# Windowed attention by chunk, its steps set between halves of the q groups, and twelve unused products after the last group

## The chip, the cores and the metric

The program runs on the 8 NeuronCores of one Trainium2 chip, the same program on each, with no traffic between them. Cores 0 to 3 are one die and cores 4 to 7 the other. Time is device microseconds (us) of the slowest core, from the median of several executions; lower is better. Each core has TensorE (PE) for products, VectorE (DVE), ScalarE (ACT), GpSimd (POOL) and SyncE (SP), which issues nearly all DMAs.

## The reference

One inference step of a two-layer encoder, all in float32. Only layer 1's attention is touched by the change:

```python
# layer 0: x = x + mLSTM(rmsnorm(x));  x = x + swiglu(rmsnorm(x))
# shared K/V of the result: rmsnorm, one projection, rotary on K (4 heads of 64)
# layer 1, prompt streams: 16 query heads of 64, 4 per K/V head
q = rope((xn @ w_q).reshape(B, S, 16, 64), META + arange(S))      # chunks of 64 tokens
kb, vb = band(k_real), band(v_real)        # a chunk sees itself and the chunk before it (128 keys)
s_meta = einsum(q, k_meta) * scale         # and 16 pinned meta keys
s_loc  = einsum(q, kb) * scale             # masked where there is no chunk before
p = softmax(concat([s_meta, s_loc, sink])) # a learned sink per head, dropped after the softmax
out = (p_meta @ v_meta + p_loc @ vb) @ w_o
# sample streams: 16 new tokens against 16 meta keys, 64 cached keys and the 16 new ones
x = x + out;  x = x + swiglu(rmsnorm(x));  y = rmsnorm(x)
```

## The kernel before

Each core owns 128 prompt tokens and one sample stream. It works on 224 columns (N0): 16 meta tokens, a halo of 64 tokens before its own, its own 128, and 16 sample tokens. In layer 1 only the last 144 (N1 = 128 + 16) are computed. Activations lie with features on the 128 partitions and tokens along the columns.

**Weights.** Every weight tile is 128x1024 float32 (512 KB). SP streams the tiles in one fixed order into `raw` (4 slots). ACT rounds a tile into `ring_hi` (fp32r), DVE writes the rest into `ring_lo` (6 ring slots); `split_to` is this pair of steps, and tiles are split up to five ahead (AHEAD). A product is then taken as hi x (hi, lo) and lo x hi, by `wide`: one product of 288 columns and one of 144 in layer 1. A *group* is 8 such pairs over one tile, into one of four PSUM banks. Its last product increments `used`, which frees the ring slot.

**Order of the work.** Everything is written out by hand, each engine has its own program, and semaphores tie them. Around the change the stream is: down projection of layer 0, 2 `kk` tiles (keys), 2 `vv` tiles (values), 8 `q1` tiles (queries), 8 `o1` tiles (output projection), then 44 `gu1` and 22 `dn1` tiles of layer 1's feed-forward.

**A q group i** gives two heads (features u = 0 and 1). Then: ACT takes the first half out of PSUM (`rope_first`), DVE adds the second (`rope_halves`), PE swaps halves of heads by a product with a permutation (`swap_halves`, L1030), DVE multiplies by the sine (`rope_sine`, L1539) and POOL by the cosine and adds (L713, L719).

**An attention item** is one q tile (items 0 to 7) or the sample stream (8); the order is 0 to 6, 8, 7 (`STEPS`). Its steps are `scores` on PE, `maxima` on DVE, `exponentials` on ACT, `sums` on DVE, `normalise` on POOL (DVE for the last ones), `probs_t` on PE (transposes), `probs_out` on ACT, `values` on PE, `attn_round` on ACT and `attn_low` on DVE, which leaves the item in `xb`, the input of the output projection. `scores` of a prompt item are, for each head, a mask product of 2 rows by 208 columns (L1050) and a key product of 64 rows by 208 columns (L1051): each of 128 queries meets all 208 keys, and the mask removes those outside its window. Iteration i of the loop on PE is: q group i, `swap_halves` of i-1, `values` of i-4, `scores` of i-2, `probs_t` of i-3; after group 7 five more iterations have no group.

**After the attention** PE waits for all nine items, then does the 8 `o1` groups. Per group DVE adds both halves to the residual `h` (L1468, L1471), ACT and DVE round the new column block into `xa` (`x_round`, `x_low`), and DVE and ACT split one more tile. The first `gu1` group takes `xa` block by block as these come (`x_lo[6]`).

## Time and profile before

| | |
|---|---|
| Median of 3 runs | 646.92 us (643.65 to 647.43) |
| The profiled execution | 647.89 us, span 646.1 us on core 4 |
| Spans of the 8 cores | 640.8, 637.6, 636.6, 640.6, 646.1, 645.0, 640.9, 635.5 us |
| Mean granted clock, cores 0 to 7 | 0.964, 0.969, 0.972, 0.964, 0.970, 0.971, 0.967, 0.977 |
| Busy on core 4: PE, DVE, ACT, POOL | 603.6, 444.8, 360.0, 71.4 us |

The span is first to last instruction of a core. A clock of 1 is 2.4 GHz, one of 0.5 is 1.2 GHz. All rows quoted later are of core 4, the slowest, unless they say another.

### The profile page before, as it was taken

Reading aid. Unit: us, or ns where it says so; the run is one execution under the profiler, and the core shown is the slowest. Engines: PE = TensorE matmul, PEld = TensorE weight load, DVE = VectorE, ACT = ScalarE, POOL = GpSimd, SP = SyncE. Lnnn points to the kernel's source line nnn. Section 1 sums busy time; section 2 is a strip of 40 time slices with the busy share of each in tenths; the row PEclk is TensorE's granted clock in tenths of the full one; section 3 lists DMA queues with packets and bytes.
Section 4 is the critical chain, followed back from the end, with each engine's and each line's share of the span. In section 5 each row is a group of like instructions: output and inputs, shape, how many; then the busy total and the mean of one; then the engine's idle time right before and its main releaser. Section 6 shows DMA issues by size and latency. Waiting matters only on the chain.

```text
span 646.1 us, 10444 instructions; the slowest of 8 cores (635.5 to 646.1 us)
## 1 busy us (share of the span) xinstructions
PE 603.6 (93%) x3973; PEld 552.1 (85%) x3973; DVE 444.8 (69%) x834; ACT 360.0 (56%) x695; POOL 71.4 (11%) x88
## 2 busy tenths in 40 slices
PE   2899999999998999999999999899889999988995
PEld 2799988887876798999999999887579998987995
DVE  4672898734446785879986677766528788887674
ACT  3456654543243474667765565665437766666563
POOL 0040000500002330000000111143003000000121
PEclk9999999999998999999999999999669999999898
DMA  5887248423420189777867567753108787877881
GB/s 148 244 276 230 98 137 253 129 87 112 131 66 0 59 198 182 226 226 223 239 212 220 153 207 224 200 165 117 46 27 249 207 245 227 252 226 229 233 251 42
DMA packets 31450, 113.04 MB, mean 175 GB/s; under 512 B 3528, under 2 KB 3992, under 8 KB 31400
## 3 DMA queue, kind: packets, MB, share of 16 engines
q1 hardware_dynamic: 31256, 111.84, 59.1%
q8 instruction: 32, 0.52, 0.4%
q10 hardware_dynamic: 144, 0.53, 0.3%
q14 instruction: 18, 0.15, 0.1%
HBM read 110.25 MB, written 2.33 MB: 174 GB/s over the span
## 4 chain that ended last, share of the span: by engine, by line
PE 66%; DMA 13%; DVE 13%; ACT 3%; issue 3%; SPq 1%; POOL 0%; DVEq 0%; ACTq 0%
PE psum L793 27%; PE psum L794 12%; DMA raw<-in_weights 11%; PE psum L745 6%; PE psum L746 6%; PE psum L747 6%; DVE ring_lo L1147 6%; PE psum L1051 1%; DMA raw<-in_xt 1%; PE psum L1070 1%; PE psum L1050 1%; DMA raw<-in_xm 1%; DVE hid L1244 1%; DVE hid L1506 1%; ACT ring_hi L386 1%
## 5 line engine op out<-in xcount | busy, mean ns | idle before, releaser
L386 ACT ACTIVATE ring_hi<-raw 128x1024 fp32r<-128x1024 f32 x193 | 201.7, 1055 | 125.4 <-DMA raw<-in_weights 80.4
L1147 DVE TENSOR_TENSOR ring_lo<-raw,ring_hi 128x1024 fp32r<-128x1024 f32 x193 | 235.1, 1228 | 46.0 <-ACT ring_hi L386 45.9
L793 PE MATMUL psum<-xa,ring_hi 128*128 128x448 f32 (+1 forms) x864 | 247.6, 361 | 8.5 <-DVE hid L1244 4.7
L794 PE MATMUL psum<-xa,ring_lo 128*128 128x224 f32 (+1 forms) x864 | 214.6, 248 | 0.0
L793 PEld LDWEIGHTS psum<-xa,ring_hi 128*128 128x128 f32 x864 | 162.2, 188 | 18.6 <-DVE hid L1244 6.2
L794 PEld LDWEIGHTS psum<-xa,ring_lo 128*128 128x128 f32 x864 | 165.3, 191 | 0.0
L793 PE MATMUL psum<-hid_hl,ring_hi 128*128 128x448 f32 (+1 forms) x352 | 102.2, 365 | 2.8 <-DVE hid_hl L1514 2.2
L794 PE MATMUL psum<-hid_hl,ring_lo 128*128 128x224 f32 (+1 forms) x352 | 88.2, 251 | 0.0
L793 PEld LDWEIGHTS psum<-hid_hl,ring_hi 128*128 128x128 f32 x352 | 68.2, 194 | 6.2 <-DVE hid_hl L1514 2.6
L794 PEld LDWEIGHTS psum<-hid_hl,ring_lo 128*128 128x128 f32 x352 | 69.3, 197 | 0.0
L745 PE MATMUL psum<-wk_hi,ring_hi 128*128 128x264 f32 x112 | 33.9, 303 | 14.3 <-DVE wk_lo L1179 11.0
L1244 DVE TENSOR_TENSOR gate_n<-gate_n,psum 128x224 f32<-128x224 f32 (+1 forms) x60 | 20.6, 343 | 38.2 <-ACT gate_n L455 37.9
L793 PE MATMUL psum<-xb,ring_hi 128*128 128x448 f32 (+1 forms) x144 | 43.8, 377 | 1.6 <-DVE xb L1152 0.7
L674 POOL TENSOR_TENSOR square_sum<-square_sum,squares 128x224 f32<-128x224 f32 (+1 forms) x30 | 33.8, 1128 | 79.2 <-ACT squares L395 78.3
L455 ACT ACTIVATE gate_n<-psum 128x224 f32<-128x224 f32 (+1 forms) x60 | 18.8, 313 | 37.1 <-PE psum L794 37.1
L794 PE MATMUL psum<-xb,ring_lo 128*128 128x224 f32 (+1 forms) x144 | 36.9, 256 | 0.0
L672 POOL COPY square_sum<-squares 128x224 f32<-128x224 f32 (+1 forms) x5 | 3.4, 689 | 292.6 <-ACT squares L395 292.6
L745 PEld LDWEIGHTS psum<-wk_hi,ring_hi 128*128 128x128 f32 x112 | 22.7, 203 | 15.0 <-issue 10.9
L746 PE MATMUL psum<-wk_lo,ring_hi 128*128 128x264 f32 x112 | 33.3, 297 | 0.0
L747 PE MATMUL psum<-wk_hi,ring_lo 128*128 128x264 f32 x112 | 33.3, 297 | 0.0
L793 PEld LDWEIGHTS psum<-xb,ring_hi 128*128 128x128 f32 x144 | 28.6, 198 | 4.0 <-DVE xb L1152 1.4
L794 PEld LDWEIGHTS psum<-xb,ring_lo 128*128 128x128 f32 x144 | 29.1, 202 | 0.0
...
## 6 DMA issues: line engine op xcount, KB each, us to landing
...
```

The lines of the kernel that those rows point to most:

```text
L386: act.activation(hi, x, ACT.Copy).then_inc(w_hi, 1)
L455: act.activation(dst, psum[:, bank, 0:N0 - c0], ACT.Copy).then_inc(first_d, 1)
L674: pool.tensor_tensor(acc[:, c0:N0], acc[:, c0:N0], sq[:, j % 2, c0:N0], ALU.add).then_inc(sum_done, 1)
L745: pe.matmul(out, wh, xh, start=first, stop=False)
L746: pe.matmul(out, wh, xl, start=False, stop=False)
L747: return pe.matmul(out, wl, xh, start=False, stop=last)
L793: pe.matmul(out[:, 0:2 * n], hi, x[:, k, :, c0:N0], start=first, stop=False)
L794: return pe.matmul(out[:, 0:n], lo, x[:, k, 0, c0:N0], start=False, stop=last)
L1050: pe.matmul(out, row_hi[:], mask_hi[:], start=True, stop=False)
L1051: m = pe.matmul(out, q1[r, z, 0:OWN], k1[r, b, 0:KEYS], start=False, stop=True)
L1147: dve.tensor_tensor(lo, x, hi.bitcast(F32), ALU.subtract).then_inc(w_lo, 1)
L1244: dve.tensor_tensor(dst, dst, psum[:, bank, n:2 * n], ALU.add).then_inc(done, 1)
```

## The change

**Scores.** The 128 queries of an item are cut in their two chunks c, and both heads of the q tile lie in one block-diagonal operand `q_diag` (two 64x64 blocks, the rest zero), so that one key product of 128 rows by 144 columns (two chunks and the meta keys) gives 64 queries of both heads. One product of 34 rows by 292 columns (L1119 of the new program) writes the sink and the mask of the first core ahead of it. Two key products (L1121) take the place of two mask and two key products. The sink is now a column of the scores, so its separate exponential, two small DVE steps and a sum are gone.

**Values.** The meta keys' part is a product of its own (32 rows, L1152), and each chunk has one (L1155): six products in place of four. Values and keys are laid out by chunk; the `vv` products take 128 and 96 tokens in place of twice 112. One of the two swaps of the keys is set between the two `vv` tiles.

**Order.** On PE each q group is cut in two halves of 4 pairs. Between them stand `swap_halves` of s-1 and `values` of s-3; behind the second half stand `scores` of s-1 and `probs_t` of s-2. So scores follow their group one group sooner. The two adds of a rotated q tile are shared between POOL and DVE (`add_q`). ACT loads the exponential table early (`warm`).

**After the last group.** Twelve products of 448 columns, whose result nobody reads, stand at four places (`keep_clock`). The first four `o1` groups do 7 of their 8 pairs ahead of the last item; `values(8)` stands behind the first; then come the four last pairs, each of which increments `used`.

**Elsewhere.** During layer 0's feed-forward POOL clears four tensors and copies the sink rows; SP has two more small loads, and four output DMAs in place of two (0.60 MB in place of 0.46 MB).

```diff
+    def add_q(engine, i, u, done):
+        n, rows, g = N_KK + i, slice(64 * u, 64 * u + 64), i % GROUP
+        own = lambda x: x[rows, n % 2, 0:OWN].rearrange("p (c t) -> p c t", c=2)
+        engine.tensor_tensor(qb[rows, i % 4, :, 64 * u:64 * u + 64], own(ra), own(rb), ALU.add)
+        engine.tensor_tensor(qsb[rows, i // GROUP, 64 * u + TS * g:64 * u + TS * g + TS], ra[rows, n % 2, OWN:N1], rb[rows, n % 2, OWN:N1],
+                             ALU.add).then_inc(done, 1)
...
+            act.wait_ge(rst, 6)
+            act.wait_ge(used, AT["vv", 1] + 1)
+            act.activation(v1[:, 0, :], psum[:, G_VV % 4, 0:256], ACT.Copy, scale=rstdc[:, 0:1]).then_inc(v1_act, 1)
+            split_to(up_to(AT["vv", 1] + AHEAD))
+            act.wait_ge(v1_act, 1)
+            act.activation(v1[64:P, 1, :], v1[64:P, 0, :], ACT.Copy).then_inc(v1_act, 1)
+            act.wait_ge(v1_dve, 2)
+            act.activation(vm[64:VBN, :], vs[64:VBN, :], ACT.Copy, scale=field("meta_rows")[64:VBN, :]).then_inc(v1_act, 1)
+            rope_first(N_KK, G_Q1, OWN0, (used, AT["q1", 0] + 1), -SCORE_SCALE)
+            split_to(up_to(AT["q1", 0] + AHEAD))
+            for i in range(1, N_Q1):
+                rope_first(N_KK + i, G_Q1 + i, OWN0, (used, AT["q1", i] + 1), -SCORE_SCALE)
+                split_to(up_to(AT["q1", i] + AHEAD))
+                exponentials(i - 1)
+                if i >= 2:
+                    probs_out(i - 2)
+                    attn_round(i - 2)
+            probs_out(6)
+            exponentials(7)
+            exponentials(8)
+            attn_round(6)
+            probs_out(7)
+            probs_out(8)
+            attn_round(7)
+            attn_round(8)
...
+            pool.wait_ge(rope_cos, N_KK)
+            pool.wait_ge(ev, G_VV)
+            for src, dst in ((slice(OWN0, OWN0 + CHUNK), kb[:, :, 1, CHUNK:LOCAL]), (slice(OWN0 + CHUNK, SMP0), kb[:, :, 1, 0:CHUNK]),
+                             (slice(SMP0, N0), ks[:, :, CKEYS:])):
+                pool.tensor_tensor(dst, ra[:, :, src], rb[:, :, src], ALU.add).then_inc(k_add, 1)
+            for i in range(N_Q1):
+                rope_cosine(N_KK + i, OWN0)
+                if i:
+                    pool.wait_ge(rcp, i)
+                    normalise(pool, i - 1, nrm)
+                pool.wait_ge(rope_cos, N_KK + i + 1)
+                pool.wait_ge(ev, G_Q1 + i + 1)
+                if i >= 4:
+                    pool.wait_ge(scd, i - 3)
+                add_q(pool, i, 0, q_low)
...
+                swap_halves(b, 5 + b, 0, N0)
+            def q_bank(i):
+                if i == 0:
+                    pe.wait_ge(rope_sum, N_KK)
+                elif i == 2:
...
+            def q_half(i, b):
+                hi, lo = blocks(AT["q1", i], P)
+                if b == 0:
+                    q_bank(i)
+                    ready(AT["q1", i])
+                for k in range(4 * b, 4 * b + 4):
+                    if i == 0:
+                        pe.wait_ge(x_lo[4], k + 1)
+                    m = wide(psum[:, (G_Q1 + i) % 4, :], hi[:, k, :], lo[:, k, :], xa, k, OWN0, k == 0, k == KD - 1)
+                if b == 1:
+                    m.then_inc(used, 1)
...
+                z, x = ITEMS[n], scored(n)
+                if n == 0:
+                    pe.wait_ge(att_c, 4)
+                    pe.wait_ge(k_add, 5)
+                if n >= 2:
+                    pe.wait_ge(smd, 2 * (n - 1))
+                i = z if z < 8 else N_Q1 - 1
+                pe.wait_ge(q_low, i + 1)
+                pe.wait_ge(q_high, i + 1)
                 if z < 8:
-                    b = z // GROUP
-                    if n == 0:
-                        pe.wait_ge(att_c, 3)
-                    pe.wait_ge(rpe, N_KK + z + 1)
-                    for u in range(2):
-                        r, out = slice(64 * u, 64 * u + 64), psum[:, bank + u, 0:KEYS]
-                        pe.matmul(out, row_hi[:], mask_hi[:], start=True, stop=False)
-                        m = pe.matmul(out, q1[r, z, 0:OWN], k1[r, b, 0:KEYS], start=False, stop=True)
+                    pe.matmul(psum[:, score_bank(n), 0:ROWS_M], srow[0:LO_ROW + 2, z, :], mrow[0:LO_ROW + 2, :], start=True, stop=True)
+                    for c in range(2):
+                        m = pe.matmul(x[:, c, 1:], qb[:, z % 4, c, :], kb[:, z // GROUP, c, :], start=False, stop=True,
+                                      skip_group_check=True)
...
             def probs_t(n):
-                z = STEPS[n]
-                pe.wait_ge(*((nrm, n + 1) if n < NORM_DVE else (nrm_late, n - NORM_DVE + 1)))
+                pe.wait_ge(*((nrm, n + 1) if n < LATE else (nrm_late, n - LATE + 1)))
...
+                for o, c0, w in ((0, 1, LOCAL), (256, PKEYS + 1 - 32, 32)) if ITEMS[n] < 8 else ((0, 1, CKEYS), (256, 1 + CKEYS, TS)):
+                    for c in range(2):
+                        m = pe.transpose(psum[0:w, 6, o + P * c:o + P * c + P], sm[:, n % 2, c, c0:c0 + w], ident)
                 m.then_inc(ptd, 1)
...
             def values(n):
-                z = STEPS[n]
+                z, p = ITEMS[n], pt[:, n % 2, :]
                 pe.wait_ge(pte, 2 * n + 2)
...
-                if z < 8:
-                    for u in range(2):
+                for u in range(2):
+                    out = psum[64 * u:64 * u + 64, 7, 0:P]
+                    if z < 8:
                         kv = 2 * (z // GROUP) + u
-                        out, vs = psum[64 * u:64 * u + 64, 7, 0:OWN], slice(64 * kv, 64 * kv + 64)
-                        pe.matmul(out, vt1[0:HT, 0, vs], pt[0:HT, n % 2, P * u:P * u + P], start=True, stop=False)
-                        m = pe.matmul(out, vt1[0:KEYS - HT, 1, vs], pt[0:KEYS - HT, n % 2, 256 + P * u:256 + P * u + P], start=False,
-                                      stop=True)
-                else:
-                    for kv in range(KVH):
-                        b, u = kv // 2, kv % 2
-                        out, vs = psum[64 * u:64 * u + 64, 7, 64 * b:64 * b + 64], slice(64 * kv, 64 * kv + 64)
-                        pe.matmul(out, vc[0:CKEYS, vs], pts[0:CKEYS, 64 * kv:64 * kv + 64], start=True, stop=False)
-                        m = pe.matmul(out, vt1[SMP_ROW:HT, 1, vs], pts[SMP_ROW:HT, 256 + 64 * kv:256 + 64 * kv + 64], start=False,
-                                      stop=True)
+                        hs = slice(64 * kv, 64 * kv + 64)
+                        pe.matmul(out, vm[64:96, hs], p[64:96, 256:512].rearrange("p (c u q) -> p c u q", c=2, u=2)[:, :, u, :],
+                                  start=True, stop=True)
+                        for c in range(2):
+                            m = pe.matmul(out[:, 64 * c:64 * c + 64], v1[:, c, hs], p[:, P * c + 64 * u:P * c + 64 * u + 64], start=False,
+                                          stop=True, skip_group_check=True)
...
-            for i in range(N_ATT):
-                if i < N_Q1:
-                    group(G_Q1 + i, AT["q1", i], xa, 4 if i == 0 else None, OWN0)
-                if 0 <= i - 1 < N_Q1:
-                    swap_halves(N_KK + i - 1, (G_Q1 + i - 1) % 4, 2 * N1, N1)
-                if at_step(i - 4):
-                    values(i - 4)
-                for n in abreast(i - 2)[0:1]:
-                    scores(n)
-                if at_step(i - 3):
-                    probs_t(i - 3)
-                for n in abreast(i - 2)[1:]:
-                    scores(n)
...
+            for s in range(N_Q1):
+                q_half(s, 0)
+                if s:
+                    swap_halves(N_KK + s - 1, (G_Q1 + s - 1) % 4, 2 * N1, N1)
+                if s >= 3:
+                    values(s - 3)
+                q_half(s, 1)
+                if s:
+                    scores(s - 1)
+                if s >= 2:
+                    probs_t(s - 2)
+            def keep_clock(n):
+                for _ in range(n):
+                    pe.matmul(psum[:, (G_Q1 + 6) % 4, 0:2 * N0], xa[:, 0, 0, 0:P], xa[:, 0, :, :], start=True, stop=True)
+            swap_halves(N_KK + 7, (G_Q1 + 7) % 4, 2 * N1, N1)
+            values(5)
+            pe.wait_ge(ev, G_Q1 + 7)
+            keep_clock(4)
+            probs_t(6)
+            scores(7)
+            scores(8)
+            values(6)
+            keep_clock(4)
+            probs_t(7)
+            keep_clock(1)
+            probs_t(8)
+            values(7)
+            keep_clock(3)
+            def o_part(j, ks_):
+                hi, lo = blocks(AT["o1", j], P)
+                for k in ks_:
+                    m = wide(psum[:, (G_O1 + j) % 4, :], hi[:, k, :], lo[:, k, :], xb, k, OWN0, k == 0, k == KD - 1)
+                return m
+            pe.wait_ge(x_lo[5], N_ITEM - 1)
+            for j in range(4):
+                bank_free(G_O1 + j)
+                ready(AT["o1", j])
+                o_part(j, range(KD - 1))
                 if j == 0:
-                    pe.wait_ge(x_lo[5], 9)
+                    values(8)
+            pe.wait_ge(x_lo[5], N_ITEM)
+            for j in range(4):
+                o_part(j, (KD - 1,)).then_inc(used, 1)
+            for j in range(4, N_O1):
...
+            for i in range(N_Q1):
+                rope_halves(N_KK + i, G_Q1 + i, OWN0, -SCORE_SCALE)
+                if i:
+                    maxima(i - 1)
+                split_to(up_to(AT["q1", i] + AHEAD))
+                if i:
+                    sums(i - 1)
+                rope_sine(N_KK + i, (G_Q1 + i) % 4, 2 * N1, OWN0)
+                dve.wait_ge(ev, G_Q1 + i + 1)
+                dve.wait_ge(rope_cos, N_KK + i + 1)
+                if i >= 4:
+                    dve.wait_ge(scd, i - 3)
+                add_q(dve, i, 1, q_high)
+                if i >= 2:
+                    attn_low(i - 2)
+            for n in (7, 8):
+                maxima(n)
+            for n in (7, 8):
+                sums(n)
+                dve.wait_ge(rcp, n + 1)
+                normalise(dve, n, nrm_late)
+            attn_low(6)
+            attn_low(7)
+            attn_low(8)
```

PE in the middle of the q stage, one iteration of before, between two q groups (row tiles of the stationary operand aside, the form at the end is columns of the stationary by columns streamed; L1030 swap, L1086 and L1087 values, L1050 mask, L1051 keys, L1070 transposes; dots are left out where a second head repeats its rows):

```order
L1030 MATMUL psum<-rope_t,small 128x144 [waits rope_sum]
L1086 MATMUL psum<-probs_t,v_tm 64x128 [waits x_lo5,probs_t_ev]
L1087 MATMUL psum<-probs_t,v_tm 64x128
...
L1050 MATMUL psum<-mask_hi,row_hi 128x208 [waits rope_e,exp_sink]
L1051 MATMUL psum<-k_t,q_t 128x208
...
L1070 MATMUL psum<-small,probs_b 112x128 [waits probs_t_ev,normed]
```

The same iteration of the changed program; behind L1155 stand the same three values of the other head and then half a q group (L840, L841):

```order
L1067 MATMUL psum<-rope_t,small 128x144 [waits rope_sum]
L1152 MATMUL psum<-probs_t,v_meta 64x128 [waits x_lo5,probs_t_ev]
L1155 MATMUL psum<-probs_t,v_chunks 64x64 x2
...
L1119 MATMUL psum<-mask_rows,sink_rows 128x292 [waits q_high_half,q_low_half,exp_probs]
L1121 MATMUL psum<-k_chunks,q_diag 128x144 x2
L1137 MATMUL psum<-small,probs_b 128x128 [waits probs_t_ev,normed]
...
L1137 MATMUL psum<-small,probs_b 32x128 x2
```

The values moved ahead of half a group, the scores behind it; six value products stand for four, and three score products for four. The second place is PE after the last q group of the changed program, from the last transposes of items 8 and 7 to the first `o1` pair (L1161 and L1162 are the values of the sample item, L1179 the unused products):

```order
L1179 MATMUL psum<-xa 128x448 x4
L1137 MATMUL psum<-small,probs_b 80x128 [waits probs_t_ev,normed_late]
...
L1179 MATMUL psum<-xa 128x448
L1137 MATMUL psum<-small,probs_b 128x128 [waits probs_t_ev,normed_late]
...
L1161 MATMUL psum<-probs_t,v_cache 64x64 [waits x_lo5,probs_t_ev]
L1162 MATMUL psum<-probs_t,v_sample 64x64
...
L1179 MATMUL psum<-xa 128x448 x3
L840 MATMUL psum<-xb,ring_hi 128x288 [waits w_lo,ev,x_lo5]
```

In before, `values` of item 7 stand between its transposes and the first `o1` pair; now they stand behind seven pairs of `o1`.

## Rows read from the trace of the kernel before

**Rows 1.** The page's slices: granted TensorE clock in tenths, 40 equal slices

```profile
PEclk9999999999998999999999999999669999999898
```

**Rows 2.** Span and mean granted clock of the slowest core

```profile
core 4: 646.1 us, clock 0.970
```

**Rows 3.** Core 4 by windows: length, busy PE, PEld, DVE, ACT, POOL, clock, DMA

```profile
420.30:450.20 29.90, 29.90 (x210) 25.08 (x211) 19.30 (x50) 17.84 (x51) 11.85 (x19) 1.00 0.43 138
450.20:475.60 25.40, 20.79 (x120) 13.53 (x118) 10.28 (x37) 10.46 (x43) 3.14 (x5) 0.63 0.13 42
475.60:480.60 5.00, 4.95 (x22) 4.95 (x23) 0.97 (x3) 0.95 (x3) 0.00 (x0) 0.50 0.00 0
520.00:600.00 80.00, 72.67 (x553) 70.09 (x553) 65.23 (x126) 51.27 (x106) 0.00 (x0) 0.98 0.81 240
```

**Rows 4.** Core 4 by windows where the clock falls

```profile
454.00:456.00 2.00, 1.51 (x12) 0.91 (x12) 1.82 (x5) 1.26 (x7) 0.43 (x1) 1.00 0.00 0
456.00:458.00 2.00, 1.98 (x8) 1.12 (x7) 0.95 (x4) 0.00 (x0) 0.90 (x2) 0.68 0.75 262
```

**Rows 5.** Timeline of PE, start of the q stage (start, length, operation, idle before)

```profile
418.11 0.92 PE L1030 MATMUL psum<-rope_t,small 128*128 128x224 f32 x4
420.28 0.40 PE L793 MATMUL psum<-xa,ring_hi 128*128 128x288 f32 x1 [1.25 <-DVE rope_b L1539]
```

**Rows 6.** Timeline of PE, the last q group and behind it, full clock

```profile
448.19 0.38 PE L793 MATMUL psum<-xa,ring_hi 128*128 128x288 f32 x1
...
450.20 0.45 PE L1030 MATMUL psum<-rope_t,small 128*128 128x144 f32 x2
450.58 0.45 PE L1086 MATMUL psum<-probs_t,v_tm 112*64 112x128 f32 x4
...
451.18 0.36 PE L1050 MATMUL psum<-mask_hi,row_hi 2*128 2x208 f32 x1
451.47 0.62 PE L1051 MATMUL psum<-k_t,q_t 64*128 64x208 f32 x2
...
452.85 0.65 PE L1070 MATMUL psum<-small,probs_b 128*112 128x128 f32 x4
453.34 0.41 PE L1030 MATMUL psum<-rope_t,small 128*128 128x144 f32 x2
```

**Rows 7.** Timeline of PE, the waits before the output projection

```profile
454.24 0.45 PE L1086 MATMUL psum<-probs_t,v_tm 112*64 112x128 f32 x4 [0.49 <-ACT probs_t L632]
...
468.74 0.48 PE L1093 MATMUL psum<-probs_s_t,v_cache 80*64 80x64 f32 x2 [0.86 <-ACT probs_s_t L635]
469.15 0.47 PE L1094 MATMUL psum<-probs_s_t,v_tm 16*64 16x64 f32 x2
...
475.65 0.61 PE L793 MATMUL psum<-xb,ring_hi 128*128 128x288 f32 x1 [0.71 <-DVE xb L1595]
```

**Rows 8.** Timeline of ACT, steps of one item

```profile
448.47 0.38 ACT L631 ACTIVATE probs_t<-psum 112x256 f32<-112x256 f32 x1 [1.65 <-PE psum L1070]
...
449.01 0.43 ACT L614 ACTIVATE probs_b<-psum,softmax_stats 128x208 f32<-128x208 f32 x1
```

**Rows 9.** Timelines of DVE and POOL, steps of one item

```profile
447.89 0.59 DVE L1570 TENSOR_REDUCE softmax_stats<-psum 128x2 f32<-128x416 f32 x1 [0.75 <-PE psum L1051]
...
450.51 0.88 POOL L319 TENSOR_TENSOR probs_b<-probs_b,softmax_stats 128x416 f32<-128x416 f32 x1 [3.23 <-DVE softmax_stats L1589]
451.41 0.49 POOL L719 TENSOR_TENSOR q_t<-rope_a,rope_b 128x144 f32<-128x144 f32 x1
```

**Rows 10.** Timeline of DVE in the output projection

```profile
479.59 0.30 DVE L1468 TENSOR_TENSOR h<-h,psum 128x144 f32<-128x144 f32 x1 [3.99 <-PE psum L794]
...
484.91 1.22 DVE L1147 TENSOR_TENSOR ring_lo<-raw,ring_hi 128x1024 fp32r<-128x1024 f32 x1
...
486.88 1.22 DVE L1147 TENSOR_TENSOR ring_lo<-raw,ring_hi 128x1024 fp32r<-128x1024 f32 x1
...
495.19 0.37 DVE L1152 SCALAR_TENSOR_TENSOR xa<-h,small,xa 128x144 fp32r<-128x144 f32 x1 [0.34 <-ACT xa L398]
```

396 lines of the change are left out of this document (190 added, 206 removed).

## The prediction

> **What bounds the kernel now.** I read the slices of the page first. The granted clock is near full except in two places; the deep one, two slices at 6, is the end of the attention [rows 1]. The windows of core 4, the slowest [rows 2], say what happens there. Behind the last q group, from 450.20 to 475.60, PE is busy 20.79 of 25.40 us at a mean clock of 0.63, while DVE, ACT and POOL are busy 10.28, 10.46 and 3.14: nobody but PE is near full, and PE runs at half speed. The first 5.00 us of `o1` are all at 0.50 [rows 3]. Before the clock falls PE does short work with short waits (1.51 of 2.00 us busy), and it falls inside the next 2.00 us [rows 4]. The q stage ahead, 29.90 us for eight groups, is all at clock 1.00 [rows 3].
>
> From the timelines I take the steps. The key swaps begin at 418.11, and PE waits 1.25 for a DVE step of theirs before q group 0 starts at 420.28 [rows 5]. A q group takes 2.0 (448.19 to 450.20); behind it stand the swap (0.38 to the values), the values (0.60), the scores (1.67) and the transposes (0.49) [rows 6]. That makes 5.1 a step. The waits of the tail are 0.49 to 0.86 each and end on ACT or DVE; `o1` starts at 475.65 [rows 7]. DVE's first add of `o1` is at 479.59. From then DVE is the bound: its column blocks come at 486.88 - 484.91 = 1.97 each, and the last piece of `xa` is ready at 495.19 + 0.37, that is 16.0 after the first add [rows 10]. After 500 the weights bind: from 520 to 600 PE is busy 72.67 of 80 us with DMA at 0.81 and 240 GB/s [rows 3]. So what counts is when DVE's first add of `o1` comes.
>
> **Start of the q stage.** Group 0 waits no more for the sine of the keys, and one of the two swaps (half of 0.92) moves in between the `vv` tiles. It can start at 418.11 + 0.4 = 418.5, 1.8 earlier.
>
> **A step.** Of the 1.67 for scores a mask product took 0.29 (451.18 to 451.47 [rows 6]) and so a key product 0.55, each twice, for 208 columns. Now there is one mask product of 292 columns, 0.40 by columns, and two key products of 144 columns. By columns these are 0.38 each, and the swap, of 144 columns and 128 rows as they are, takes 0.38 with what follows its end. But two of the four changes between mask and keys are gone with them, so I take 0.27 each and bounds of 0.2 and 0.38: 0.95 in all (0.8 to 1.16), that is -0.7. Transposes 0.49 stay, some with 32 columns out: 0.5. Values: by columns they stay at 0.60, 2 x (128 + 64 + 64) as 4 x 128. But each head now has a product of 32 rows ahead of two of 128 rows. The nearest rows are the sample's values, which alternate 80 and 16 rows with only 64 columns: 468.74, 469.15, 469.55, four tenths each at half clock, so 0.20 at full clock even if it were all columns [rows 7]; the columns alone would be some 0.1 to 0.15. Four changes between row counts in an item at up to 0.40 each (if the cost is not clocked) are 1.6. I take 1.4, nearer to those rows since they are the only ones that alternate; bounds 0.6 and 1.6. So a full step is 2.0 + 0.38 + 0.95 + 0.5 + 1.4 = 5.2 against 5.1: the scores' gain is given back by the values.
>
> The Trainium skill ("TensorEngine Tiling (Array Packing)", section Tiling Modes) says that a change of the tiling mode drains the engine, which speaks against this layout of the values. The trace agrees as far as 0.40 per alternating product goes. Without that price the values would stay at 0.60 and the sum would end 6.4 us lower.
>
> **Waits in the q stage.** Scores follow their group one group sooner. Behind group 0 stand ACT's first half (0.3), DVE's second half (0.3), then a DVE split of 1.22 [rows 10] which itself waits for ACT's, then sine (0.3) and the adds (0.49 on POOL [rows 9]): some 3.4 after the group's end, where PE comes to `scores(0)` 2.4 after it, so a wait of about 1.1 with the copies of `v` added. In the next two steps DVE takes `maxima` (0.59 [rows 9]) ahead of its split and sine, and ACT its exponentials behind its split; I estimate 1.7 and 0.85 until the engines are in step. Together 3.7, bounds 0 and 4. Later DVE has 0.3 + 0.6 + 1.22 + 0.17 + 0.3 + 0.6 (adds, low part) = 3.2 and ACT 0.3 + 1.05 + 0.8 + 0.54 (the pair of `probs_out`, 448.47 to 449.01 [rows 8]) + 0.3 = 3.0 in a step of 5.2, so they keep up, and POOL has 0.49 x 2 + 0.88. Group 7 then ends at 418.5 + 8 x 2.0 + 7 x 0.38 + 6 x 0.95 + 5 x 0.5 + 5 x 1.4 + 3.7 = 456.1, against 450.20; but one score and two values further.
>
> **The tail.** Left behind group 7 are a swap, scores of the sample and of item 7, four values and three transposes. At full clock: swap 0.4; PE then waits for `probs_out(5)` until 2.9 (ACT: rope 0.3, split 1.05, exponentials 0.8, copies 0.54 after the group); values 1.4 to 4.3; four unused products (a pair of 432 columns takes 2.0/8 = 0.25, so each 0.2 to 0.26) and transposes end before 6; then two scores of 1.1 and 0.9, values and four unused products to 10.0; transposes and one more, a wait for ACT's copies to about 11.3, transposes, values of the sample to 13.4, three unused products to 14.1, when its low part is there. Before, 25.4 were spent there, most at half clock. So `o1` starts at 470.2, 5.4 earlier. I hold that the clock stays up: the unused products fill the four waits that were longest, and everything else is full PE work except transposes and scores.
>
> **What is given back.** In before group 0 of `o1` ends first, and DVE starts on it at 479.59. Now `used` is counted only when all four banks end: 28 pairs at 0.25 (6.9), values of item 7 (1.4), a last pair (0.25) after 470.2 make 478.7. DVE then has the same eight blocks, 16.0, ahead of it, and nothing of them was done before. Net -0.9. That PE has three more groups behind it buys nothing: PE waits some 5 us for `xa` instead. Four output transfers carry 0.14 MB more in the stretch that the weights bind: 0.6 at 240 GB/s. Sum: 647.9 - 0.9 + 0.6 = 647.6 for a profiled execution like that of before, which stood 0.97 above its median: **646.6**, so 646.5. POOL's clears and copies in layer 0 hide under POOL's idle time (busy 71.4 of 646): nothing; the extra small loads too.
>
> **Rivals.** *Faster: values cheap and no start-up waits.* If alternating costs nothing (values 0.60 to 0.9) 5 x 0.8 + 2 x 0.8 = 5.6 go, and with the waits at 0 to 2 another 2 to 3.7, up to the -8 that a start of DVE at 471 gives: 638 to 641. For it: the q stage of before has no wait inside. Against: rows 7. *Clock falls in the tail all the same* (the change does not do what it says). The transposes, scores and waits are still thin and the twelve products are 3 us of 14. The products of the tail, some 10.5 us less what hides in the waits on ACT and DVE, double: +7.2, and the first pairs of `o1` +1.4: first add 8.6 later, 655. It decides from the point where the mean work of PE in the tail is that of before 456 [rows 4]. For it: before, the clock fell with no wait above 0.5 ahead of it [rows 7] and PE busy three quarters [rows 4]. Against: four fillers where before had none. This is the rival on the other side. *The clock falls already in the start-up waits* and stays: between groups no stretch of full products is longer than a half group of 1.0. Each of seven steps at half clock costs 4.2 more, 29, and with the tail some 683. For it: waits of 1 to 2 next to thin products; against: the full clock all along before. *A fall in PE's wait for `xa`* costs at most 2.5: 649, inside my own range.
>
> The Trainium skill ("TensorE: Matmul & The Clock Gate", section Why this matters for your kernels) ties drops in the middle of a kernel to long idle gaps. By it the second rival has no chance and the forecast's tail stands; here the clock fell by 458 behind one wait of 0.49 and shorter ones, so the trace does not agree.
>
> **Numbers.** A change under 1% (6.5 us) is about what a measurement of this kernel can't tell from none; faster is below 640.5, slower above 653.4. Mine (643 to 650.5, with the fall in the wait for `xa`): 0.43. Faster, with cheap values, small waits or both: 0.27. Slower: clock falls in the tail 0.24, in the q stage 0.06, together 0.30. The range is 636 to 657: it leaves out the 683 (0.06) and some 0.12 for the outer ends of the first two rivals.
>
> **What would show it.** Values: the distance from L1152 to the next product, 0.3 and over if alternating costs. Waits of PE ahead of `scores` in the first three steps. Group 7's end near 456; `o1` at 470; the clock at 1.00 between (rival: 0.5 on some cores, and those the slowest); DVE's first add near 478.7 and its last `x_low` 16.0 later. I am wrong in the main if DVE's first add is earlier than 475 or later than 483, or if it doesn't carry to the end because the weights were late anyhow.

## Result and profile after

The changed kernel takes 657.22 us (median of 4 runs, 654.63 to 658.51) against 647.17: 1.0166 times before, 95% interval 1.0139 to 1.0192. It is slower by 1.7%, where I forecast no change. The ratio leaves out one execution of before in the chip's slower state (699.94 us). The profiled execution took 657.44 us.

Every core is slower, not only the last one (view of spans and clocks, changed kernel):

```profile
core 0: 655.6 us, clock 0.972
core 3: 650.6 us, clock 0.964
core 4: 650.6 us, clock 0.977
```

The slices of its page, which is of core 0, now the slowest, against [rows 1]:

```profile
PEclk9999999999998999999999999879879899999899
```

The deep hole of two slices at 6 is gone. In its place stand several shallow ones, and the first of them (slices 26 and 27, from 410 to 442 us) lies in the `vv` tiles and the start of the q stage, where before had none.

Core 4 again by windows, cut at the places that the prediction names (length, busy PE, PEld, DVE, ACT, POOL, clock, DMA share, GB/s); these answer to [rows 3]:

```profile
410.91:420.98 10.07, 8.16 (x55) 7.89 (x54) 5.72 (x11) 4.12 (x7) 2.27 (x2) 0.83 0.56 181
420.98:463.50 42.52, 37.29 (x254) 31.73 (x252) 26.16 (x58) 20.75 (x57) 14.30 (x30) 0.92 0.34 111
463.50:479.23 15.73, 13.57 (x89) 9.78 (x87) 5.84 (x16) 7.41 (x25) 1.80 (x4) 1.00 0.10 34
479.23:488.26 9.03, 9.03 (x73) 8.45 (x73) 0.29 (x2) 1.23 (x2) 0.00 (x0) 1.00 0.01 2
427.00:433.00 6.00, 5.18 (x22) 4.72 (x22) 3.99 (x8) 2.07 (x6) 1.16 (x3) 0.50 0.28 91
```

The first four follow each other: the `vv` tiles, the q stage, the tail, and `o1` up to DVE's first add. The tail is what the change set out to speed up, and it did: 15.73 us at clock 1.00, for 25.4 at 0.63. The q stage took 42.52 in place of 29.9; not all of that is loss, as one swap, two values, one score and one set of transposes that stood behind group 7 now stand ahead of its end. The last row shows that six us of it ran at half clock.

Core 4 is one of three cores on which the clock stayed up in the tail. On core 0, which sets the time, the same stretch took 3.1 us more:

```profile
464.28:483.13 18.85, 16.86 (x88) 12.15 (x87) 5.84 (x16) 7.41 (x25) 1.80 (x4) 0.80 0.10 29
```

The same stretches as means over the eight cores, from the timelines (us; the last column is from DVE's last piece of `xa` to the end of the span):

| kernel | `vv` tiles | q stage | tail | `o1` to first add | add to last `xa` | rest |
|---|---|---|---|---|---|---|
| before | 7.5 | 29.9 | 24.9 | 3.9 | 16.1 | 146.4 |
| changed | 9.9 | 42.9 | 17.1 | 9.3 | 15.1 | 145.4 |

Of the changed kernel's 11.1 us at the last `xa` (505.1 against 494.0), the `vv` stretch brings +2.4, the q stage +13.0, the tail -7.8, the start of DVE +5.4, the eight blocks -1.0; the `vv` tiles began 1.0 earlier. About as much is left at the end: the mean span is 650.5 against 640.4. So on the mean hardly anything of the loss was hidden behind the weights; on core 4 alone it was 7.8 at the last `xa` (503.37 against 495.56) and 4.5 at the end of the span.

Where the q stage loses (timeline of PE, core 4 of the changed kernel):

```profile
415.90 0.87 PE L1067 MATMUL psum<-rope_t,small 128*128 128x224 f32 x2 [1.91 <-DVE rope_t L1630]
...
426.23 0.69 PE L1067 MATMUL psum<-rope_t,small 128*128 128x144 f32 x2 [2.02 <-DVE rope_t L1630]
...
429.45 0.58 PE L1119 MATMUL psum<-mask_rows,sink_rows 34*128 34x292 f32 x1 [0.82 <-POOL q_sample L326]
429.96 1.33 PE L1121 MATMUL psum<-k_chunks,q_diag 128*128 128x144 f32 x4
...
434.70 0.40 PE L1119 MATMUL psum<-mask_rows,sink_rows 34*128 34x292 f32 x1 [0.28 <-POOL q_sample L326]
```

The first is the key swap that now stands between the `vv` tiles; the second is the swap of q group 0 in the middle of group 1, and the third the first scores. Between them the products take double time (1.33 for the keys; 0.76 in the rows below). From then on all steps are alike:

```profile
440.48 0.40 PE L1119 MATMUL psum<-mask_rows,sink_rows 34*128 34x292 f32 x1
440.80 0.76 PE L1121 MATMUL psum<-k_chunks,q_diag 128*128 128x144 f32 x4
441.40 0.60 PE L1137 MATMUL psum<-small,probs_b 128*128 128x128 f32 x4
442.78 0.45 PE L1067 MATMUL psum<-rope_t,small 128*128 128x144 f32 x2
443.65 0.43 PE L1152 MATMUL psum<-probs_t,v_meta 32*64 32x128 f32 x2 [0.42 <-ACT probs_t L644]
444.01 0.45 PE L1155 MATMUL psum<-probs_t,v_chunks 128*64 128x64 f32 x4
444.38 0.43 PE L1152 MATMUL psum<-probs_t,v_meta 32*64 32x128 f32 x2
444.74 0.45 PE L1155 MATMUL psum<-probs_t,v_chunks 128*64 128x64 f32 x4
...
446.25 0.40 PE L1119 MATMUL psum<-mask_rows,sink_rows 34*128 34x292 f32 x1
```

A step is 446.25 - 440.48 = 5.77. Scores take 0.92, the values 1.47 (443.65 to about 445.12, where the next half group begins), and PE waits 0.42 for an ACT copy in every step. The same copy makes the longest wait of the tail, 3.2 us behind group 7:

```profile
466.74 0.43 PE L1152 MATMUL psum<-probs_t,v_meta 32*64 32x128 f32 x2 [1.41 <-ACT probs_t L644]
```

The unused products stand behind it.

Why those two swaps come late is in DVE and ACT (same kernel and core):

```profile
411.84 1.28 ACT L624 ACT_TABLE_LOAD   x1
...
413.24 1.99 ACT L399 ACTIVATE ring_hi<-raw 128x1024 fp32r<-128x1024 f32 x2
...
425.01 0.50 ACT L661 ACTIVATE v_meta<-v_sample,small 32x256 f32<-32x256 f32 x1 [2.13 <-DVE v_sample L1663]
425.54 0.29 ACT L618 ACTIVATE rope_t<-psum 128x144 f32<-128x144 f32 x1
```

```profile
414.32 1.22 DVE L1245 TENSOR_TENSOR ring_lo<-raw,ring_hi 128x1024 fp32r<-128x1024 f32 x1 [3.27 <-ACT ring_hi L399]
415.46 0.68 DVE L1630 SCALAR_TENSOR_TENSOR rope_t<-psum,rope_t 128x224 f32<-128x224 f32 x2
...
422.58 1.50 DVE L1245 TENSOR_TENSOR ring_lo<-raw,ring_hi 128x1024 fp32r<-128x1024 f32 x1
424.00 0.47 DVE L1662 TENSOR_SCALAR v_chunks<-psum,rstd_col 64x256 f32<-64x256 f32 x1
424.50 0.48 DVE L1663 TENSOR_SCALAR v_sample<-psum,rstd_col 32x256 f32<-32x256 f32 x1
425.86 0.31 DVE L1630 SCALAR_TENSOR_TENSOR rope_t<-psum,rope_t 128x144 f32<-128x144 f32 x1 [0.88 <-ACT rope_t L618]
```

Ahead of the first swap a table load and a split on ACT hold up DVE's split, and DVE's `rope_t` stands behind that. The clock then was at half speed for 3.4 us of the `vv` tiles on seven cores, whose stretch took 10.1; on core 6, with the same wait of 1.91 and no fall there, it took 8.5. Ahead of the second, ACT waits 2.13 for a DVE copy of `v` before it turns to q group 0, which had ended at 423.

At the other end (DVE, core 4; these answer to [rows 10]):

```profile
488.26 0.30 DVE L1569 TENSOR_TENSOR h<-h,psum 128x144 f32<-128x144 f32 x1 [4.98 <-PE psum L841]
...
503.00 0.37 DVE L1250 SCALAR_TENSOR_TENSOR xa<-h,small,xa 128x144 fp32r<-128x144 f32 x1 [0.34 <-ACT xa L413]
```

The first add comes 9.0 after the first `o1` pair and the last piece of `xa` 15.1 later. PE then runs ahead of DVE and waits block by block for `xa` (up to 1.50 each), and the clock falls once more on all eight cores, between 501 and 506:

```profile
502.72 0.61 PE L840 MATMUL psum<-xa,ring_hi 128*128 128x288 f32 x1 [1.50 <-DVE xa L1250]
```

### The profile page after: what moved, and what is told of

It is laid out like the page before. It is cut to its first block, busy times and chain, and to the rows that moved or that the text cites. A ratio compares the mean times of both kernels' runs of the same rounds, so it can differ in the third digit from the quotient of the medians.

```text
span 655.6 us, 10512 instructions; the slowest of 8 cores (646.4 to 655.6 us)
## 1 busy us (share of the span) xinstructions
PE 608.2 (93%) x3995; PEld 559.7 (85%) x3995; DVE 450.1 (69%) x819; ACT 361.4 (55%) x688; POOL 84.4 (13%) x109
## 4 chain that ended last, share of the span: by engine, by line
PE 69%; DVE 16%; DMA 8%; ACT 3%; issue 3%; POOL 0%; DVEq 0%; SPq 0%; ACTq 0%; POOLq 0%
PE psum L840 28%; PE psum L841 13%; DVE ring_lo L1245 7%; PE psum L790 6%; PE psum L792 6%; PE psum L791 6%; DMA raw<-in_weights 6%; DMA raw<-in_xt 1%; PE psum L1155 1%; PE psum L1121 1%; PE psum L1152 1%; DMA raw<-in_xm 1%; PE psum L1179 1%; ACT probs_b L634 1%; DVE hid L1607 1%
## 5 line engine op out<-in xcount | busy, mean ns | idle before, releaser
L840 PE MATMUL psum<-xa,ring_hi 128*128 128x448 f32 (+1 forms) x864 | 251.3, 365 | 7.2 <-DVE xa L1250 3.7
L841 PE MATMUL psum<-xa,ring_lo 128*128 128x224 f32 (+1 forms) x864 | 216.3, 250 | 0.0
L840 PEld LDWEIGHTS psum<-xa,ring_hi 128*128 128x128 f32 x864 | 164.6, 190 | 16.1 <-DVE xa L1250 4.5
L841 PEld LDWEIGHTS psum<-xa,ring_lo 128*128 128x128 f32 x864 | 167.7, 194 | 0.0
L840 PE MATMUL psum<-hid_hl,ring_hi 128*128 128x448 f32 (+1 forms) x352 | 100.6, 362 | 2.8 <-DVE hid_hl L1615 1.9
L841 PE MATMUL psum<-hid_hl,ring_lo 128*128 128x224 f32 (+1 forms) x352 | 87.9, 250 | 0.0
L840 PEld LDWEIGHTS psum<-hid_hl,ring_hi 128*128 128x128 f32 x352 | 67.3, 191 | 5.9 <-DVE hid_hl L1615 2.2
L841 PEld LDWEIGHTS psum<-hid_hl,ring_lo 128*128 128x128 f32 x352 | 68.6, 195 | 0.0
L840 PE MATMUL psum<-xb,ring_hi 128*128 128x448 f32 (+1 forms) x144 | 43.0, 370 | 0.3 <-DVE xb L1250 0.2
L790 PEld LDWEIGHTS psum<-wk_hi,ring_hi 128*128 128x128 f32 x112 | 22.7, 203 | 16.5 <-issue 12.5
L841 PE MATMUL psum<-xb,ring_lo 128*128 128x224 f32 (+1 forms) x144 | 36.4, 253 | 0.0
L840 PEld LDWEIGHTS psum<-xb,ring_hi 128*128 128x128 f32 x144 | 28.0, 195 | 2.6 <-DVE xb L1250 0.9
L841 PEld LDWEIGHTS psum<-xb,ring_lo 128*128 128x128 f32 x144 | 28.4, 197 | 0.0
```

What stands on the lines that cost most here:

```text
L790: pe.matmul(out, wh, xh, start=first, stop=False)
L840: pe.matmul(out[:, 0:2 * n], hi, x[:, k, :, c0:N0], start=first, stop=False)
L841: return pe.matmul(out[:, 0:n], lo, x[:, k, 0, c0:N0], start=False, stop=last)
```

## Experiments

Ratios are to the kernel before, run on the same chip. The changed kernel stands at 1.0166. Tail and q stage are means over the eight cores of the profiled execution.

| run | kernel | ratio (95%) | q stage | tail | `o1` to add | mean span |
|---|---|---|---|---|---|---|
| 1 | changed, `v_meta` later | 1.0226 (1.0198 to 1.0255) | 40.1 | 19.2 | 10.0 | 649.5 |
| 2 | changed, two groups ahead | 1.0121 (1.0074 to 1.0169) | 43.2 | 16.9 | 6.6 | 644.3 |
| 3 | changed, meta values 128 rows | 1.0085 (1.0057 to 1.0113) | 40.1 | 15.0 | 9.2 | 643.5 |
| 4 | changed, no unused products | 1.0270 (1.0193 to 1.0347) | 43.5 | 17.8 | 13.8 | 654.3 |
| 5 | before, 25 unused products | 0.9961 (0.9931 to 0.9991) | 29.9 | 22.9 | 2.2 | 636.1 |
| 6 | changed, swaps behind `vv` | 1.0252 (1.0203 to 1.0302) | 45.8 | 21.1 | 9.9 | 653.5 |
| 7 | changed, copies first | 1.0108 (1.0058 to 1.0158) | 40.2 | 15.3 | 10.4 | 646.8 |
| 8 | changed, all five edits | 0.9974 (0.9948 to 1.0000) | 40.0 | 14.4 | 5.6 | 635.8 |
| 9 | before, 18 unused, `o1` ahead | 0.9975 (0.9956 to 0.9995) | 29.9 | 20.8 | 6.6 | 636.3 |
| 10 | changed, edits 2, 3, 7 | 0.9994 (0.9967 to 1.0021) | 38.0 | 14.1 | 5.0 | 638.6 |
| 11 | before, 12 unused products | 0.9985 (0.9962 to 1.0008) | 29.9 | 23.5 | 3.5 | 636.5 |
| 12 | before, `o1` ahead | 0.9988 (0.9972 to 1.0004) | 29.9 | 22.9 | 6.5 | 638.9 |

**Run 1.**

```diff
-            act.wait_ge(v1_dve, 2)
-            act.activation(vm[64:VBN, :], vs[64:VBN, :], ACT.Copy, scale=field("meta_rows")[64:VBN, :]).then_inc(v1_act, 1)
             rope_first(N_KK, G_Q1, OWN0, (used, AT["q1", 0] + 1), -SCORE_SCALE)
             split_to(up_to(AT["q1", 0] + AHEAD))
+            act.wait_ge(v1_dve, 2)
+            act.activation(vm[64:VBN, :], vs[64:VBN, :], ACT.Copy, scale=field("meta_rows")[64:VBN, :]).then_inc(v1_act, 1)
```

> One edit of the changed kernel: ScalarE copies the meta values (v_meta) behind rope_first of q group 0 and its split, no more ahead of them. In the changed kernel PE waits 2.02 us for rope_t in the middle of q group 1, ScalarE's rope_first of group 0 having stood 2.13 behind this copy, which waits for VectorE; the clock then is at 0.5 for 8 us and the stage from its first product to the first steady step is some 6 us longer than its products. Theory (the start-up waits are queueing on ScalarE, and the clock falls with them): the wait ahead of that swap falls below 0.5, the clock stays at 1, and the time falls by 4 to 6 us. Rival (VectorE's split, sine and adds are the chain, and scores one group sooner are too early whatever ScalarE does): the wait moves to the first scores, under 2 us are gained.

The wait ahead of the swap fell from 2.02 to 1.17, and waits of 1.00 and 0.99 stood ahead of the first two scores: 3.2 in all, so the total hardly moved and the rival is right on that. But the clock no longer fell in the q stage on seven of the eight cores, and the stage was 2.7 us shorter on core 4; on core 6, the one where it fell, the wait ahead of the swap was still 1.75. The time rose all the same, since the tail went wrong; the mean span did not rise (649.5 against 650.5). Two cores of this one execution, each in a window over its tail:

```profile
463.65:479.40 15.75, 13.60 (x88) 9.77 (x86) 5.84 (x16) 7.40 (x25) 1.80 (x4) 1.00 0.10 35
```

```profile
456.43:479.11 22.68, 20.69 (x88) 14.61 (x87) 5.93 (x16) 7.39 (x25) 1.80 (x4) 0.61 0.08 25
```

The same 88 products, once 15.75 us at clock 1.00 (core 4) and once 22.68 at 0.61 (core 6). Four cores took 22 to 22.7, four 15.8 to 17.4. On core 6 the clock had fallen in the q stage too; on cores 3, 5 and 7, whose tails took as long, it had not.

**Run 2.** In the changed kernel's last loops, `range(4)` becomes `range(2)` twice and `range(4, N_O1)` becomes `range(2, N_O1)`.

> One edit of the changed kernel: two groups of the output projection, not four, are done up to their last pair ahead of the last item; the other six are whole. Theory (VectorE is the bound behind the attention and its start is set by the first count of used): the first add of the residual comes two groups of seven pairs sooner, 3.4 us, and the time falls by about 3.4, and by up to 3 more if PE's wait for the first feed-forward input, in which the clock falls in the changed kernel, gets shorter. Rival (weights bind behind it, so it is hidden): the add comes sooner and the time does not move by more than 1 us.

The theory holds in place and about in size. On core 4 the first add comes 5.6 after the first pair, not 9.0:

```profile
484.05 0.30 DVE L1569 TENSOR_TENSOR h<-h,psum 128x144 f32<-128x144 f32 x1 [1.53 <-PE psum L841]
```

The clock's fall behind `o1` is gone on six cores. The ratio went from 1.0166 to 1.0121, some 3 us, though the two intervals touch.

**Run 3.**

```diff
+            pool.memset(pt[:, :, 256:512], 0.0)
+            pool.memset(vm[:], 0.0)
...
-                        pe.matmul(out, vm[64:96, hs], p[64:96, 256:512].rearrange("p (c u q) -> p c u q", c=2, u=2)[:, :, u, :],
+                        pe.matmul(out, vm[:, hs], p[:, 256:512].rearrange("p (c u q) -> p c u q", c=2, u=2)[:, :, u, :],
```

> One edit of the changed kernel: the product of the meta keys' values takes 128 rows, of which all but 32 are zero, in place of 32 rows; columns and count are the same. POOL clears the two tensors in layer 0. In the changed kernel the six value products of an item take 1.47 us. Theory (the price is the change between 32 and 128 rows): 0.7 to 0.9 us an item, the steady step 5.77 falls to about 5.1, and the time by 4 to 6 us. Rival (each small product has a fixed price, whatever its rows): still 1.3 to 1.5 us an item and no change in the time.

The six products of an item on core 4, and the pair behind them:

```profile
445.47 0.43 PE L1154 MATMUL psum<-probs_t,v_meta 128*64 128x128 f32 x2 [0.42 <-ACT probs_t L644]
445.74 0.22 PE L1157 MATMUL psum<-probs_t,v_chunks 128*64 128x64 f32 x1
...
446.33 0.40 PE L842 MATMUL psum<-xa,ring_hi 128*128 128x288 f32 x1
```

They take 446.33 - 445.47 = 0.86, not 1.47, with the same columns and more rows. So the price is the change between 32 and 128 rows, 0.6 us an item. The ratio fell to 1.0085, clear of 1.0166: some 5 us, half of the loss. The rival is out.

**Run 4.** `keep_clock` issues nothing: the twelve unused products are left out.

> The changed kernel without its twelve unused products. Theory (they keep the clock up in the tail): the clock falls to 0.5 in the tail as in the kernel before, and the tail from the last q group to the output projection, 16 us in the changed kernel, takes 21 to 25; the time rises by 5 to 8 us. Rival (the clock stays up by the new order and the larger products alone): the tail shortens by the 1 to 2 us of unused work that is not inside waits, and the time falls by as much.

```profile
470.25:489.31 19.06, 16.01 (x77) 10.58 (x75) 5.94 (x16) 7.41 (x25) 1.79 (x4) 0.63 0.09 28
489.31:502.58 13.27, 13.27 (x72) 12.22 (x73) 0.29 (x1) 1.22 (x2) 0.00 (x0) 0.63 0.00 1
```

These are the tail and `o1` up to the first add on core 4, both at 0.63. All eight cores were at half clock for 14 to 27 us around the output projection; the tail itself is only 0.7 us longer on the mean, as twelve products went, and `o1` to the first add 4.5. The unused products are worth some 7 us in this kernel (1.0270 against 1.0166, the intervals just apart). The theory is right, its place half so: more of the loss is in `o1` than in the tail.

**Run 5.** Only the unused products, in the kernel before:

```diff
+                if i == N_Q1:
+                    pe.wait_ge(ev, G_Q1 + 7)
+                if i >= N_Q1:
+                    keep_clock(2 if i == N_Q1 else 4)
                 if at_step(i - 4):
                     values(i - 4)
...
+                if i == N_Q1 + 2:
+                    keep_clock(4)
                 if at_step(i - 3):
                     probs_t(i - 3)
...
+            keep_clock(3)
             for j in range(N_O1):
```

> The kernel before, with nothing of the change but unused products of 448 columns: 2 ahead of values(4), 4 each ahead of values(5) to values(8) and of probs_t(7), 3 ahead of the output projection, 25 in all. The q stage keeps its 5.0 us a step. Theory (the unused products are what is worth having, and the rest of the change costs): the clock stays at 1 in the tail of 25 us, which takes 17 to 19, the first groups of the output projection take 2.0 in place of 3.9, and the time is 6 to 9 us below the kernel before. Rival (the clock falls all the same, since the small products between are thin): at most 1 us, or slower by the 5 us of unused work.

Core 4, and then core 3 of the same execution, over the tail:

```profile
449.87:471.09 21.22, 20.27 (x145) 13.74 (x144) 10.19 (x37) 10.40 (x43) 3.13 (x5) 1.00 0.16 50
```

```profile
448.63:476.81 28.18, 27.20 (x145) 18.63 (x144) 10.20 (x37) 11.06 (x43) 3.14 (x5) 0.71 0.11 38
```

On seven cores the clock stayed up but for 4 us at most, and on the mean of all eight the first add stood 25.1 behind group 7 in place of 28.8. On core 3 it fell for 17 us and that core took 28.18, more than before. Over the 6 us up to its fall at 460 it had not done less than core 4 in the same place:

```profile
454.00:460.00 6.00, 5.36 (x45) 3.61 (x45) 3.34 (x14) 2.46 (x11) 1.32 (x2) 1.00 0.31 90
```

```profile
455.20:461.20 6.00, 5.38 (x44) 3.64 (x44) 3.38 (x14) 2.42 (x11) 1.32 (x2) 1.00 0.28 90
```

The first is core 3, the second core 4: PE busy 5.36 and 5.38. The mean span fell by 4.3 us but the time, which is that of the slowest core, by 0.4%. Smaller than the theory said: the unused products cost time of their own, and one core in eight pays twice.

**Run 6.** `swap_halves(b, 5 + b, 0, N0)` goes out of the loop over the `vv` tiles into one behind it.

> One edit of the changed kernel: both swaps of the keys stand behind the second vv tile again. In the changed kernel PE waits 1.91 us there between the two tiles on all cores and the clock falls for 3.4 us on seven of the eight in the second tile. Theory (this wait is new and is paid): q group 0 starts 1.9 to 3.5 us sooner after the first vv product (7 to 8 us, not 10), and the time falls by 2 to 4 us. Rival (the weights or the later start-up waits take it back): the waits ahead of the swap of q group 0 and of the first scores grow by as much and under 1 us is left.

The `vv` stretch fell from 9.9 to 6.4, and 2.9 of these 3.5 us came back in the q stage: PE waited for the swap of group 0 not 2.02 but (core 5; 4.73 to 4.76 on all)

```profile
419.23 0.85 PE L1067 MATMUL psum<-rope_t,small 128*128 128x144 f32 x2 [4.76 <-DVE rope_t L1631]
```

as DVE's chain through the keys and `v` ends only 1.0 sooner (14.3 us behind the first `vv` product, not 15.3). The clock was then down for 10 to 14 us in the q stage, and for 20 in the tail and `o1` of six cores. The rival is right, and the clock adds to it.

**Run 7.**

```diff
-                exponentials(i - 1)
                 if i >= 2:
                     probs_out(i - 2)
+                exponentials(i - 1)
+                if i >= 2:
                     attn_round(i - 2)
```

> One edit of the changed kernel: in each step ScalarE does probs_out(i-2) ahead of exponentials(i-1), no more behind. PE waits 0.42 us for this copy in every steady step of the changed kernel. Theory (it is only the order on ScalarE): the wait is gone, the step takes 5.35 in place of 5.77, the time falls by about 2 us. Rival (the exponentials, half a us later, then hold up VectorE's sums, POOL and the transposes): the wait moves to probs_t and the step stays at 5.77.

```profile
447.25 0.40 PE L1120 MATMUL psum<-mask_rows,sink_rows 34*128 34x292 f32 x1
...
449.93 0.43 PE L1153 MATMUL psum<-probs_t,v_meta 32*64 32x128 f32 x2
...
452.53 0.40 PE L1120 MATMUL psum<-mask_rows,sink_rows 34*128 34x292 f32 x1
```

No wait is left and the step is 452.53 - 447.25 = 5.28. The wait was an order of two steps on ACT and nothing more. 1.0108 against 1.0166, some 4 us, though the intervals overlap a little.

The edit also shortens the first wait of the tail, from 1.41 to 0.62:

```profile
465.50 0.43 PE L1153 MATMUL psum<-probs_t,v_meta 32*64 32x128 f32 x2 [0.62 <-ACT probs_t L644]
```

In the profiled executions of the changed kernel and of runs 1 to 4 and 6, which all have the 1.41, the clock fell 3.4 to 5.2 us behind group 7, right after this wait, on 25 of 48 cores. In runs 7, 8 and 10, with 0.62, it fell there on none of 24; where it fell in their tails, it fell 12.8 us or more behind group 7.

**Run 8.** Runs 1, 2, 3, 6 and 7 in one kernel.

> The changed kernel with five edits: v_meta copied behind rope_first of group 0, both key swaps behind the vv tiles, the meta values over 128 rows, probs_out ahead of the exponentials, and two groups of the output projection ahead of the last item in place of four. Theory (the losses are apart and add up): start-up some 5 us shorter, the step 4.8 in place of 5.77 (5 us over the stage), the first add 3.4 us sooner after the output projection's start; 10 to 14 us below the changed kernel, so 2 to 5 below the kernel before. Rival (the clock decides): moving the place and density of PE's work in the tail makes the clock fall there on most cores, as it did on four of eight when v_meta alone was moved, and 5 us or more are lost again: no faster than the kernel before.

Some 12 us below the changed kernel, as much as the theory asks. Runs 2, 3 and 7 gave some 3, 5 and 4 by themselves and add up to it; what runs 1 and 6 lost by themselves does not show. Against before, 0.9974 with an interval that reaches 1: not shown to be faster. Its clock still fell in the start of the q stage on all cores, for 7 to 14 us.

**Run 9.** Run 5 without its last two places of unused products, and in their stead:

```diff
-            for j in range(N_O1):
...
+            pe.wait_ge(x_lo[5], 8)
+            for j in range(2):
+                bank_free(G_O1 + j)
+                ready(AT["o1", j])
+                o_part(j, range(KD - 1))
                 if j == 0:
-                    pe.wait_ge(x_lo[5], 9)
+                    values(8)
+            pe.wait_ge(x_lo[5], 9)
+            for j in range(2):
+                o_part(j, (KD - 1,)).then_inc(used, 1)
+            for j in range(2, N_O1):
```

> The kernel before with two edits: 18 unused products in the tail (as in the kernel before with 25, without the last two places), and in place of those two, seven of the eight pairs of each of the first two groups of the output projection, done while item 7 is still underway; values(8) stands behind the first seven. Theory (useful work in the last waits keeps the clock as well as unused work, and is not repeated): 21.5 us from the last q group to the output projection become about 17, the first add comes some 1 to 3 us sooner than with 25 unused products, and the time is 1 to 3 us below that kernel's 0.9961 of before, so 0.992 to 0.995. Rival (the last item ends when it ends): the output projection starts sooner but the first add does not come sooner, and the ratio is 0.996 again.

The last `values` moves out of the loop to where the diff has it. Neither shown better nor worse than run 5. Where the clock stayed up (core 4) the first add stood 23.9 behind group 7 and the span was 629.5; on cores 1 and 5 the clock was down for 20 us, and their tails took 24.

**Run 10.** Runs 2, 3 and 7 together.

> The changed kernel with three edits, each of which made it faster by itself: meta values over 128 rows (1.0085 of before), probs_out ahead of the exponentials (1.0108), two output groups ahead of the last item (1.0121), against 1.0166 of the changed kernel. Left out against the kernel with five edits (0.9974) are the two that made it slower by themselves: v_meta behind rope_first and both key swaps behind the vv tiles. Theory (those two are harmful, for they set the clock's fall elsewhere): faster than with five edits, 0.992 to 0.995. Rival (they shorten the start-up by 3 to 4 us, and what they lost alone they lost by chance of where the clock fell in the tail, a tail that is denser now): slower than with five edits, 0.999 to 1.003.

All eight tails took 14.1 us, the only kernel in which they were alike, and still it is no faster than run 8. So the two edits that were bad alone were not bad for themselves; there the rival is right. What is left over here is the q stage, 38.0, which has the fall of its clock on every core. Against before, on the mean up to the last `xa`: `vv` +2.0, q stage +8.1, tail -10.8, start of DVE +1.1, blocks -0.9, and `vv` 0.4 earlier: the tail's gain is spent ahead of it.

**Run 11.** Run 5 with `keep_clock` of 1 or 2 in place of 2 or 4, 2 for 4, and 1 for 3.

> The kernel before with 12 unused products at the same places where 25 stood (1, 2, 2, 2, 2, 2, 1). Theory (the clock needs PE's waits filled, and half the filling is not enough): the clock falls in the tail on most cores for 10 us and more, ratio 0.998 to 1.001. Rival (12 suffice, as they do in the changed kernel, and the rest of the 25 only lengthened the tail): the clock stays up, the tail takes 19 in place of 21.5, ratio 0.991 to 0.994.

The clock fell for 17 to 24 us on six of eight cores, as the theory says; the ratio of 0.9985 can't be told from 1. Half the filling is not enough in this order.

**Run 12.** The edit of run 9 in the kernel before with no unused products.

> The kernel before with nothing but the two output groups done up to their last pair ahead of the last item, and no unused product. Theory (the clock is already at 0.5 when these pairs come, so it is work moved into two waits of 0.7 us): the output projection's two groups at half speed take 7 us around the last item, the first add comes at most 1 us sooner; ratio 0.997 to 1.000. Rival (full products ahead of the last item lift the clock sooner): the clock is back before 476 on core 4 and the first add 2 to 3 us sooner; ratio 0.994 to 0.997.

The clock was down for 17 to 27 us on all cores, and the first add stood 29.4 behind group 7 on the mean, against 28.8. Work moved ahead at half clock gives nothing, as the theory says.

## Why the prediction was wrong

The time lies just above my range, and the sign was one that I gave 0.30. DVE's first add on core 4 came at 488.3, not 478.7. The 9.6 us are 2.5 at the start of the q stage, 4.9 in it, 1.6 in the tail and 0.5 behind it. With edits 2, 3 and 7 the kernel stands at 0.9994 (run 10), about where I had put the changed kernel without them; it gets there by cheap values and a sooner start of DVE, which I had not counted on. Step by step:

- **What bounds the kernel.** Right: the delay at the last `xa` (11.1 on the mean) is the delay of the spans (10.1), and edits that moved the first add moved the time, but for run 5, where the mean span moved and the slowest core hardly.
- **Start of the q stage: this step failed.** I had it 1.8 earlier and it was 0.7 later, though the `vv` tiles began 1.5 sooner on core 4: the stretch took 10.07, where 418.5 leaves 6.1. I counted the swap that moved ahead as 0.4 of work, with its operand there. In before it would have been there:

```profile
413.54 0.68 DVE L1244 TENSOR_TENSOR rope_t<-rope_t,psum 128x224 f32<-128x224 f32 x2
```

  The last product of the first `vv` tile starts at 415.22 in that trace, a microsecond after both `rope_t` are done. But the change also moved the steps ahead of `rope_t`: a split on ACT came behind the roots and the early table load (`warm`, 1.28), so DVE waited 3.27 and `rope_t` began at 415.46, where PE was done with its tile at 414.0. PE stood 1.91 between two tiles, and the fall of the clock there cost another 1.5. I had no term for what the new order on ACT does. Run 6 shows that putting the swap back does not help by itself; no run moves the table load.
- **A step.** Scores 0.95 (0.92 measured) were right. Values 1.4 (1.47) were right in kind, for run 3 takes the price away by rows alone, but in size partly by luck: I had 0.6 without the changes of rows and 0.8 for them; it is 0.86 and 0.61, some 0.15 for each of four changes and not up to 0.40. (The first rival counts this price 7 times, the sentence on the sum 8 times; there are 8 items.) The Trainium skill's rule on a drain when the tiling mode changes ("TensorEngine Tiling (Array Packing)", section Tiling Modes) agrees with this run: 0.6 us an item. "They keep up" failed: ACT had time enough in a step, but its copy stood behind the exponentials, and 0.42 was waited in each. Run 7 shows it. A sum of an engine's work over a step says nothing of the order in it. Five such waits are 2.1 of the 4.9.
- **Waits in the q stage.** 3.7 expected; 3.1 measured (2.02, 0.82, 0.28), and 3.2 in run 1. What failed here is what I left to a rival with a chance of 0.06: the clock fell with these waits on all eight cores, and that costs some 2.7 on core 4 (42.5 against 39.8 in run 1), the largest part of the 4.9. I had priced that rival at 683, with a clock that stays down in the half groups; it was back 6.8 us later, on core 3 13.7.
- **The tail: this step failed on five cores of eight.** 14.1 expected, 15.7 measured at a full clock on core 4, 17.1 on the mean as the clock fell for 3 to 10 us on five cores, the slowest among them. The unused products carry much of the clock (run 4). But I wrote that they fill the four longest waits, and the longest, 1.41 ahead of the values of item 5, has none in it; on all five cores the clock fell right behind it. That wait is again the order on ACT (run 7). I also left the scores of item 6 and the transposes of item 5 out of what stands behind group 7; they hide in the wait for ACT that I had there. The rival of a fall in the tail came in part, and more so in runs 1 and 6.
- **What is given back.** 8.5 expected, 9.03 measured, and 15.1 for DVE's blocks where I said 16.0. Run 2 shows that the count of `used` set it.
- **The wait for `xa`.** Its clock fell as I thought it might, at no price that the rest of the span shows (145.4 against 146.4 us). Nor does it show the 0.6 that I added for the larger output transfers.

The Trainium skill ("TensorE: Matmul & The Clock Gate", section Why this matters for your kernels) ties such drops to long idle gaps. The runs show it as one case among others. The changed kernel's fall in the q stage does stand behind its longest wait, 2.02. But on core 3 of run 5 the longest wait of the 6 us ahead of the fall is 0.64:

```profile
458.58 0.65 PE L1070 MATMUL psum<-small,probs_b 128*112 128x128 f32 x4 [0.64 <-DVE probs_b L319]
```

By the section alone no tail here should have lost its clock: the longest wait in any of them is 1.41.

**Open.** With the same products and waits the clock fell in the tail on some cores of an execution and not on others (runs 1, 5, 6 and 9). The wait of 1.41 goes with the early falls (run 7), but on 23 of the 48 cores that had it no fall followed at once, and what decides between them is not shown. Nor is it shown why these falls were more frequent in runs 1 and 6. I did not try unused products ahead of the values of item 5, nor the table load at another place, nor the scores one group later with the rest of the change kept; the last would show how much of the q stage's 38.0 us in run 10 is due to that.
